# Latent attention scores in two parts beside each other, and the decode state's load and norm moved, in an 8-core decoder step

## The diff under test

Scores are made in two parts that add up in PSUM: the 64 rows without rope of two heads on the two halves of the partitions, and the 32 rope rows of two heads and two blocks on the four quarters. Queries are kept in that form (`QN_`, `QP`), made in 16 units instead of 20, with ScalarE copying the rope part to its second place. The next unit's scores stand ahead of both turnings; on VectorE one mask stands ahead of both copies. There are four score buffers instead of two. The decode state and `W_UV` are loaded ahead of the wait for the projection; the decode token's norm goes into the GLA loop. Cut:

```diff
         def pe_q_unit(pe, c, m, part):
+            if x >= 3:
+                pe.wait_ge(q_rot if (x - 3) % 2 else q_act, (x - 3) // 2 + 1)
+            if part == 0:
+                pieces = [(64 * q, 64, 96 * (2 * m + q)) for q in range(2)]
+            else:
+                pieces = [(32 * q, 32, 96 * (2 * m + q) + 64) for q in range(2)] + [(64 + 32 * q, 32, 768 + 32 * (2 * m + q)) for q in range(2)]
+            for k in range(3):
+                for r, w, col in pieces:
+                    mm = pe.matmul(ps[r:r + w, bank, 0:n], W_UQ[:, k, col:col + w], CQ[:, k, f:f + n], start=(k == 0), stop=(k == 2))
...
         def act_q_unit(act, c, m, part):
+            act.wait_ge(q_dve, x // 2 + 1)
+            for r in (0, 64):
+                ins = act.copy(QP[r + 32:r + 64, m, f:f + n], QP[r:r + 32, m, f:f + n])
...
         def pe_gla(pe):
+                if u == 3:
+                    pe_gnorm(pe, NT)
             pe_gnorm(pe, NT - 1)
-            pe_gnorm(pe, NT)
...
         def pe_mla(pe):
-            def scores(u, q):
-                    mm = pe.matmul(ps[0:rows, 2 * q + b, 0:n], QH[0:96, 2 * m + q, q0:q0 + rows],
-                                   KH[2 * m + q][0:96, 512 * b:512 * b + n], start=True, stop=True)
+            def scores_nope(u):
+                if u:
+                    pe.wait_ge(m_mask, 2 * u)
+                for b in range((nb + 1) // 2):
+                    for q in range(2):
+                        r = slice(64 * q, 64 * q + 64)
+                        pe.matmul(ps[0:rows, 2 * q + b, 0:n], QN_[r, m, q0:q0 + rows], KN[m][r, 512 * b:512 * b + n], start=True, stop=False)
+            def scores_pe(u):
+                for b in range(last + 1):
+                    for q in range(2):
+                        r = slice(64 * q + 32 * b, 64 * q + 32 * b + 32)
+                        mm = pe.matmul(ps[0:rows, 2 * q + b, 0:n], QP[r, m, q0:q0 + rows], KPE[r, 512 * b:512 * b + n], start=False, stop=True)
...
             for u in range(len(MU)):
-                for q in range(2):
-                    turn(u, q)
-                    if u + 1 < len(MU):
-                        scores(u + 1, q)
+                if u + 1 < len(MU):
+                    scores_nope(u + 1)
+                    scores_pe(u + 1)
+                turn(u, 0)
+                turn(u, 1)
                 inverses(u)
                 values(u)
...
         def dve_mla(dve):
             for u in range(len(MU)):
-                turned(u, 0)
-                inverse(u)
                 if u + 1 < len(MU):
                     mask(u + 1, 0)
+                inverse(u)
+                turned(u, 0)
                 turned(u, 1)
                 if u + 1 < len(MU):
                     mask(u + 1, 1)
...
         def sp_layer0(sp):
-            sp.wait_ge(gv_ps, 2 * (NT + 1))
-            sp.dma_start(W_UQ, io["w_uq"]).then_inc(uq_in, 16)
-            sp.dma_start(COSSIN[64:96], io["cossin"]).then_inc(cs_in, 16)
-            sp.dma_start(W_UV, io["w_uv"]).then_inc(mw_in, 16)
             for h in range(GH):
                 r = slice(64 * (h % 2), 64 * (h % 2) + 64)
                 sp.dma_start(SG[r, h // 2, :], io["state"][0, 0, h]).then_inc(sg_in, 16)
+            sp.dma_start(W_UV, io["w_uv"]).then_inc(mw_in, 16)
+            sp.wait_ge(gv_ps, 2 * (NT + 1))
+            sp.dma_start(W_UQ, io["w_uq"]).then_inc(uq_in, 16)
+            for r in (0, 32):
+                sp.dma_start(COSSIN[r:r + 32], io["cossin"]).then_inc(cs_in, 16)
```

More of the change, by code:

```diff
@@ L672, in build @@
         assert o <= O_GV
-        QH = at(O_REST, NH, N0)
+        QN_, QP = at(O_REST, NH // 2, N0), at(O_REST + NH // 2 * N0, NH // 2, N0)
         o = O_REST + NH * N0
@@ L682, in build @@
         GDO = at(o, 4); o += 4
-        SG = at(o, 2, P); o += 256
+        O_X1_END = O_REST + 2 * KD * TE
+        SG = at(O_X1_END, 2, P)
+        assert o <= O_X1_END
         W_UV = at(A1_W - 1024, 2, 512)
         assert o <= A1_W - 1024
-        COS, SIN = COSSIN[:, 0, :], COSSIN[:, 1, :]
+        COS, SIN = COSSIN[0:64, 0, :], COSSIN[0:64, 1, :]
         KCOSSIN = at(O_GV + T, 2, T)
@@ L797, in build, with q_bank, pe_q_unit @@
         q_rot, q_ps, q_act, q_dve = (sem(x) for x in ("q_rot", "q_ps", "q_act", "q_dve"))
-        QU = [(c, g, j) for c in range(2) for g in range(2) for j in range(-1, 4)]
-        QN = {x: n for n, x in enumerate([x for x in QU if x[2] >= 0])}
+        QU = [(c, m, part) for c in range(2) for m in range(NH // 2) for part in range(2)]
         def queries_beside(u):
-            first = u + max(0, min(u, 14) - 2 + 1) // 2 - 2 if u >= 2 else 0
-            return QU[first:first + (2 if u < 14 and u % 2 == 0 else 1)] if u >= 2 else []
-        def pe_q_unit(pe, c, g, j):
+            first = max(u - 2, 0) + (u > 2) + (u > 4)
+            return QU[first:first + (2 if u in (2, 4) else 1)] if u >= 2 else []
+        def q_bank(x):
+            return 4 + QU.index(x) % 3
+        def pe_q_unit(pe, c, m, part):
             f, n = CH_NEED[c]
-            if (c, g, j) == QU[0]:
+            x, bank = QU.index((c, m, part)), q_bank((c, m, part))
+            if x == 0:
                 pe.wait_ge(rms_out, 5)
@@ L812, in pe_q_unit @@
                 pe.wait_ge(gv_cp, 2 * (NT + 1))
[L813 to L819, removed]
-                return
[L821 to L837, removed]
-                return
[L839 to L847, removed]
+            if x >= 3:
+                pe.wait_ge(q_rot if (x - 3) % 2 else q_act, (x - 3) // 2 + 1)
@@ new lines, in pe_q_unit @@
+            if part == 0:
[5 more added lines that the diff above has]
+                    mm = pe.matmul(ps[r:r + w, bank, 0:n], W_UQ[:, k, col:col + w], CQ[:, k, f:f + n], start=(k == 0), stop=(k == 2))
+            mm.then_inc(q_ps, 1)
@@ new lines, in act_q_unit, with dve_q_unit @@
+        def act_q_unit(act, c, m, part):
+            x, (f, n) = QU.index((c, m, part)), CH_NEED[c]
+            if part == 0:
+                act.wait_ge(q_ps, x + 1)
+                act.copy(QN_[:, m, f:f + n], ps[:, q_bank((c, m, part)), 0:n]).then_inc(q_act, 1)
+                return
+            act.wait_ge(q_dve, x // 2 + 1)
+            for r in (0, 64):
+                ins = act.copy(QP[r + 32:r + 64, m, f:f + n], QP[r:r + 32, m, f:f + n])
+            return ins
+        def dve_q_unit(dve, c, m, part):
+            if part == 0:
+                return
+            x, (f, n) = QU.index((c, m, part)), CH_NEED[c]
+            a, bank = slice(f, f + n), q_bank((c, m, part))
+            t, u = (QT[i][0:64, 0:n] for i in range(2))
+            dve.wait_ge(cs_in, 48)
+            if x > 1:
+                dve.wait_ge(q_dve, x // 2)
+            dve.wait_ge(q_ps, x + 1)
+            dve.tensor_tensor(t, ps[64:128, bank, 0:n], SIN[:, a], ALU.mult)
+            dve.tensor_tensor(u, ps[0:64, bank, 0:n], COS[:, a], ALU.mult).then_inc(q_rot, 1)
+            dve.wait_ge(q_rot, x // 2 + 1)
+            dve.tensor_tensor(QP[0:32, m, a], t[0:32], u[0:32], ALU.add)
+            dve.tensor_tensor(QP[64:96, m, a], t[32:64], u[32:64], ALU.add).then_inc(q_dve, 1)
@@ L927, in pe_gla @@
                     pe_gnorm(pe, n - 1)
+                if u == 3:
+                    pe_gnorm(pe, NT)
             pe_gnorm(pe, NT - 1)
-            pe_gnorm(pe, NT)
+        GN_ORDER = [0, NT] + list(range(1, NT))
         def gwidth(n):
@@ L934, in pe_gnorm @@
         def pe_gnorm(pe, n):
-            pe.wait_ge(gn_sq, n + 1)
-            if n:
-                pe.wait_ge(gn_r, n)
+            i = GN_ORDER.index(n)
+            pe.wait_ge(gn_sq, i + 1)
+            if i:
+                pe.wait_ge(gn_r, i)
             else:
@@ L944, in act_gnorm_squares @@
             if n:
-                act.wait_ge(gn_sum, n)
+                act.wait_ge(gn_sum, GN_ORDER.index(n))
             if n < NT:
@@ L953, in act_gnorm @@
         def act_gnorm(act, n):
-            act.wait_ge(gn_sum, n + 1)
-            if n:
-                act.wait_ge(gn_out, n)
+            i = GN_ORDER.index(n)
+            act.wait_ge(gn_sum, i + 1)
+            if i:
+                act.wait_ge(gn_out, i)
             w = gwidth(n)
@@ L961, in dve_gnorm @@
         def dve_gnorm(dve, n):
-            dve.wait_ge(gn_r, n + 1)
+            i = GN_ORDER.index(n)
+            dve.wait_ge(gn_r, i + 1)
             if n < NT:
@@ L968, in dve_gnorm @@
             dve.scalar_tensor_tensor(out=x, in0=x, scalar=g_gla, in1=r, op0=ALU.mult, op1=ALU.mult).then_inc(gn_out, 1)
-            dve.wait_ge(gn_out, n + 1)
+            dve.wait_ge(gn_out, i + 1)
             if n == NT:
@@ L990, in act_gla @@
                 act.copy(x[:, 2 * pr:2 * pr + 2, :], ps[:, 2, 0:2 * P].rearrange("p (h t) -> p h t", h=2)[:, :, 0:w]).then_inc(g_oc, 1)
+                if u == 3:
+                    act_gnorm(act, NT)
                 if pr == 1:
@@ L995, in act_gla @@
                     act_gnorm(act, n - 1)
+                if u == 2:
```

(88 more changed lines are left out.)

## The program it belongs to

```python
def mla_attend(q_lat, q_pe, kv, q_pos):                      # 8 heads
    s = einsum('bqhc,btc->bhqt', q_lat, c_kv) + einsum('bqhr,btr->bhqt', q_pe, k_pe)
    s = s * (64 + 32) ** -0.5                                # MLA_NOPE 64, MLA_ROPE 32
    s = where(k_pos <= q_pos, s, -inf)
    p = softmax(s)
    return einsum('bhqt,btc->bqhc', p, c_kv)
# even_mixer: q = rms_norm(c_q) @ w_uq -> (8 heads, 64 + 32); q_pe = rope(q[..., 64:])
# beside it gated linear attention, 4 heads, for the prompt and for one decode token from a stored state:
#   s_new = exp(last) * s + k^T v;  o = q * exp(cum) @ s + ...;  o = rms_norm(o, g_norm) * silu(g_r)
```

## Baseline

| what | value |
|---|---|
| median of 3 runs | 1513.41 us (1510.65 to 1513.79) |
| profiled execution: its time, its span (slowest core) | 1514.47 us, 1512.7 us |
| TensorE busy, share of the span | 1383.4 us, 91% |
| VectorE, ScalarE, GpSimd busy | 802.3, 491.5, 405.2 us |
| GLA loop, about | 209 to 309 us of the span |
| MLA: values and keys made, then the 24 units | 309 to 349, then 349 to 490 us |
| decode pages, until the output projection | 490 to 551 us |
| chain of waits, share of the span: TensorE, VectorE, DMA | 76%, 11%, 4% |

### Its profile

One profiled execution on the slowest core, in us unless ns is written; L12 is line 12 of the kernel. 1 busy time (PEld: TensorE's weight loads), 2 busy tenths in 40 slices (PEclk: granted clock), 3 DMA queues, 4 the chain that ended last, 5 costly groups with the idle time before them and its releaser, 6 DMA issues.

```text
span 1512.7 us, 23278 instructions; the slowest of 8 cores (1497.2 to 1512.7 us)
## 1 busy us (share of the span) xinstructions
PE 1383.4 (91%) x9568; PEld 1241.6 (82%) x9568; DVE 802.3 (53%) x1369; ACT 491.5 (32%) x890; POOL 405.2 (27%) x281
## 2 busy tenths in 40 slices
PE   6999979989999569899999999999978999998997
PEld 6998966636666459789999999999877999768996
DVE  5173326535777634898484758475787222553012
ACT  1245115532343222454242324232344212233002
POOL 3232210000000102347474757465612222000000
PEclk9999989988999779899999999999987999998998
DMA  6202140030002711103122222232303333545961
GB/s 205 84 29 63 57 120 1 4 86 5 1 2 63 231 35 57 56 13 100 56 59 81 81 74 66 74 87 68 111 1 135 120 121 130 156 173 170 277 210 54
DMA packets 27544, 132.98 MB, mean 88 GB/s; under 512 B 3040, under 2 KB 6633, under 8 KB 16080
## 3 DMA queue, kind: packets, MB, share of 16 engines
q1 hardware_dynamic: 26288, 122.06, 25.8%
q0 software_dynamic: 1152, 9.44, 2.1%
HBM read 128.70 MB, written 2.79 MB: 87 GB/s over the span
## 4 chain that ended last, share of the span: by engine, by line
PE 76%; DVE 11%; DMA 4%; ACT 3%; issue 3%; POOL 2%; SPq 0%; DVEq 0%; ACTq 0%; POOLq 0%
PE ps L457 10%; PE ps L459 10%; PE ps L458 10%; PE ps L2523 10%; PE ps L1848 5%; PE ps L1849 5%; PE ps L1850 5%; PE ps L1128 4%; PE ps L1138 2%; PE ps L826 2%; PE ps L1163 2%; DMA area<-in_cache,area 1%; DVE area L1665 1%; PE ps L1172 1%; POOL w_lo_t L391 1%
## 5 line engine op out<-in xcount | busy, mean ns | idle before, releaser
L414 POOL TENSOR_TENSOR w_lo_t<-ring,w_hi_t 128x512 fp32r<-128x512 f32 x70 | 114.6, 1662 | 371.7 <-ACT w_hi_t L405 371.7
L391 POOL TENSOR_TENSOR w_lo_t<-ring,w_hi_t 128x512 fp32r<-128x512 f32 (+1 forms) x136 | 191.3, 1430 | 75.9 <-ACT w_hi_t L387 75.8
L457 PE MATMUL ps<-x,w_hi_t 128*128 128x386 f32 (+6 forms) x376 | 124.5, 331 | 3.6 <-DVE x L1678 2.3
L391 POOL TENSOR_TENSOR w_lo_t<-area,w_hi_t 128x512 fp32r<-128x512 f32 x60 | 88.1, 1472 | 144.1 <-ACT w_hi_t L387 144.1
L458 PE MATMUL ps<-x,w_hi_t 128*128 128x386 f32 (+6 forms) x376 | 122.5, 326 | 0.0
L459 PE MATMUL ps<-x,w_lo_t 128*128 128x386 f32 (+6 forms) x376 | 122.2, 325 | 0.0
L457 PE MATMUL ps<-hh,w_hi_t 128*128 128x354 f32 (+1 forms) x352 | 115.3, 328 | 3.7 <-DVE hl L2007 3.7
L459 PE MATMUL ps<-hh,w_lo_t 128*128 128x354 f32 (+1 forms) x352 | 114.7, 326 | 0.0
L458 PE MATMUL ps<-hl,w_hi_t 128*128 128x354 f32 (+1 forms) x352 | 114.5, 325 | 0.0
L1848 PE MATMUL ps<-th,w_hi_t 128*128 128x354 f32 x320 | 104.6, 327 | 4.5 <-POOL w_lo_t L391 2.0
L2523 PE MATMUL ps<-area,ring 128*128 128x129 f32 x848 | 101.3, 282 | 5.8 <-ACT area L1712 4.5
(11 more groups left out here) (369 smaller groups left out, 3331.9 us busy)
## 6 DMA issues: line engine op xcount, KB each, us to landing
ring<-in_w_fi SPq DMA_DIRECT2D x36, 1024.0 KB, 6.0
ring<-in_w_l SPq DMA_DIRECT2D x18, 1024.0 KB, 6.0
ring<-in_w_fo SPq DMA_DIRECT2D x8, 1024.0 KB, 7.1
area<-in_w_fi SPq DMA_DIRECT2D x8, 1024.0 KB, 14.9
ring<-in_w_a SPq DMA_DIRECT2D x6, 1024.0 KB, 6.0
ring<-in_w_fo SPq DMA_DIRECT2D x8, 704.0 KB, 4.5
area<-in_w_fo SPq DMA_DIRECT2D x8, 704.0 KB, 4.9
ring<-in_w_oa SPq DMA_DIRECT2D x4, 1024.0 KB, 9.5
```

Source lines behind the costliest of these rows:

```text
L391: pool.tensor_tensor(piece_at(w_lo_t, n), piece_src(n), f32(piece_at(w_hi_t, n)), ALU.subtract).then_inc(p_lo.sem, 1)
L414: ins = pool.tensor_tensor(w_lo_t[:, pair_of(s), c], raw[:, s % 2, c], f32(w_hi_t[:, pair_of(s), c]), ALU.subtract)
L457: pe.matmul(out, lh[k], rh[k], start=(k == 0), stop=False)
```

## A guess before measuring

TensorE was taken to bound both changed stages. Waits less cheaper scores added 36 us in the MLA units, and gains around them took off 19: 1513.4 + 36 - 19 = 1530 us, range 1508 to 1550.

## Measured

The kernel now needs 4.6% more time.

The kernel got slower: 1583.65 us (median of 9 runs) against 1512.97 us (10 runs), a ratio of 1.0461 with a 95% interval of 1.0449 to 1.0473, some 70 us. In some executions the cores of one die or of both show a lower granted clock and the time is longer; the ratio leaves these out. The forecast was 1530 us, 1508 to 1550.

The account below looks back on a forecast made before the run.

Parts of the forecast that it names:

- TensorE bounds both stages: MLA units and GLA loop: TensorE's work sets the time; in the MLA units it is busy 132.91 of 138 us.
- Waits for the two copies: MLA units: second turning and values wait for VectorE's copies, 15 us per pair of heads against 3 to 4 before.
- a risk without a price: Slow side of the forecast: gaps could lower the granted clock, 0.98 before the change; no size given.
- Scores in parts: MLA units: split scores for 1,024 keys, two heads, take about 2.6 us instead of two times 1.88; about 10 us less.
- 6.5 us for the state: GLA part: TensorE's wait of 6.5 us for the decode state goes away.
- 7 us for four query units: GLA part: 4 of 20 query units at 1.9 us each go, about 7 us less.
- 3 us for the decode norm: Behind the GLA loop: the decode norm gives back 3 of the 3.9 us idle at the next stage.
- 2 to 3 us for the decode query products: Decode query products, made on two halves of the array's rows, may give 2 to 3 us.
- The later stages only move with it: Pages and stages behind the MLA units: they shift in time, with no gain or loss of their own.

## Afterwards

### Why the prediction was wrong

The main cause of the slowdown is the new order in the MLA units: scores of the next unit ahead of both turnings, and a mask ahead of both copies. The order alone, put into the kernel before with its two score buffers, took it from 1513 to 1630 us. In the changed kernel the 24 units went from 141 to 228 us; with VectorE's order taken back and all split scores put between the two turnings they took 166 us. The loss has two halves of like size: TensorE's waits grew from 5 to 52 us, and its busy time from 135 to 176 us, for about the same work, as the granted clock of the stage fell from 0.97 to 0.78. All other stages together gained 18 us.

Step by step:

- **TensorE bounds both stages.** Right for the kernel before: it was busy for 135 of 141 us in the units and for 80 of 89 us in the GLA loop.
- **Waits for the two copies: 15 us for each pair of heads against 3 to 4, some 46 us more in four pairs.** The rise is right: 47 us, from 5 to 52 for all of TensorE's waits in the stage; both levels had been put some 8 us too high. For one unit of 1,024 keys the forecast had 1.3 us of wait ahead of the second turning and 1.3 us ahead of the values; the trace has 1.41 and 0.95 us at full clock, and the unit takes 8.97 us where it took 6.85.
- **The step that failed: the waits were priced as waits alone.** The clock was 0.98 before and the forecast left it there; its fall stood in one sentence as a risk without a price. It cost about 40 us by the busy times. Filling the waits with 200 idle products, which gave TensorE more to do, took the kernel from 1584 to 1552 us and the clock from 0.78 to 0.98: at least 31 of the 40 us are the clock's answer to the waits. In "TensorE: Matmul & The Clock Gate" of the Trainium skill, section "Loop structure matters more than you think", it stands that the loop nest decides whether matmuls stay warm. The runs agree: with the products of before and only their order changed, the clock of the units went from 0.97 to 0.74. In the changed kernel the same turning takes 1.07 us in one unit and 1.94 us in another, with no wait in the stage over 1.7 us.
- **Scores in parts save 2.6 us for each pair of heads, 10 us in all.** Mis-sized: at full clock it is 0.5 to 0.8 us, 2 to 3 us in all. Products on different rows do run beside each other. But the forecast took 1.88 us for the whole scores of a head, where two such groups start 1.72 us apart, and the parts cost more than their columns. For two heads and 1,024 keys the parts took 1.92 and 1.07 to 1.14 us, together 3.0 us against 3.44 for whole scores. For 512 keys they took 1.06 and 1.06 us against 1.72: each part takes 0.2 us more than the 0.85 us of its columns. Over the six widths of a round that makes about 14.5 us against 15.0 to 15.2, and TensorE's busy time of a round at full clock is 33 us with the parts as without. The Trainium skill, "TensorEngine Tiling (Array Packing)", section "Key Properties", says that changing the tiling mode drains TensorE. That fits the 0.2 us in each part, but no run here tells the drain from a start-up cost of the same size.
- **6.5 us for the state, 7 us for four query units, 3 us for the decode norm, 2 to 3 us for the decode query products: 19 us.** The sum is right, 18.8 us, but its terms moved against each other, and that they made up for one another was luck. TensorE's wait ahead of the state's product fell from 6.7 to 0.7 us, and the stretch up to it by 7.8 us. TensorE's time for the query products fell by 7.2 us, from 42.2 to 35.0, but the loop up to its last product got only 4.7 us shorter, as the decode norm now stands in it with a wait of 1.5 us. Behind the loop 2.8 us went; the idle time at the next stage, which was to give 3 us back, grew from 3.9 to 4.6 us. The stage with the decode queries fell by 3.5 us. In it those products fell from 6.2 to 2.0 us, at a granted clock of 0.58 before and 1.00 after, so that part of this gain is the clock's.
- **The later stages only move with it.** Right: 1021.7 and 1022.1 us.

Put together: 1513 - 19 + 47 for the waits gives 1541 us, and about 40 us of clock are the rest. So the direction and the waits were right, and the time fell outside the range because the waits' effect on the clock had no price.

What stays open: whether the parts could pay in an order where both copies are hidden. Both other orders that were tried with them ended above the kernel before: 1526 us, against 1513 us, with the parts in the two gaps and the masks last; and cores at 1512 to 1519 us against 1499 to 1510 us with both parts between the turnings. The change also has ScalarE make the next unit's exponential of head 0 behind the copy of the inverses, and it doubles the score buffers. No run took either back alone; the loss does not need them, as the order put into the kernel before cost 117 us without them.

### What to carry to other kernels

Work that a busy TensorE does between two steps of a chain is what hides that chain; moving it ahead, "so that it is done early", opens the gap again and gains nothing. When an edit gives a stage that TensorE bounds a wait of a microsecond in each unit, price the waits and then price the stage's TensorE work again at a lower clock: here the second term was as large as the first. A cheap test for the clock's share is to fill the waits with products that nobody reads; if the kernel gets faster, the clock was part of it.

### What the runs showed of the hardware

- Short waits can bring the clock down: with 52 us of waits over 24 units, none over 1.7 us, the granted clock was 0.78 over the 228 us of the units, and 0.52 in single ones, where it was 0.97 with 5 us of waits. With the waits filled by products it was 0.98.
- Work that gives no result can shorten a kernel: 200 products more in those waits, 31 us less.
- Four products of 32 rows and 512 columns on four quarters of the rows took 1.07 to 1.14 us together, where one after the other, at the 0.86 us of a whole product, they would take 3.4 us: about 3 times faster. "TensorE: Matmul & The Clock Gate" in the Trainium skill, section "Part 3: Packing small matmuls — row/col tiling", has 3.07 times for this packing, and the trace agrees. Two products of 64 rows took 1.06 us, 1.6 times faster.
- 24 small products of one column on alternating halves of the rows took 2.0 us at a granted clock of 1.00, where on one half they took 6.2 us at 0.58. As an estimate from the two clocks, somewhat under half of the 6.2 us is the clock's, and the halves bring it from about 3.6 to 2.0 us.
